# One weight load per expert cut by rows: four transfers of eight rows and one of ninety-six

## The diff under test

In each of jobs 1 to 7 the load with number 10 of 21 is issued as five transfers in place of one: rows 0 to 7, 8 to 15, 16 to 23, 24 to 31, and rows 32 to 127 together. The same bytes go to the same place, and each transfer adds 16 to the semaphore of the place, so the count that TensorE waits for is now the sum over the transfers issued into that place.

```diff
--- before.py
+++ after.py
@@ -72,7 +72,10 @@
 
 
 PLACE_OF = places_in_turn()
-LOADS_BEFORE = [PLACE_OF[:t].count(name) for t, name in enumerate(PLACE_OF)]
+FEW = 8
+FEW_ROWS = 32
+UNEVEN = {MOE_LOADS * job + 10 for job in range(1, EXPERTS)}
+TRANSFERS = [PAIR if name == "split" else FEW_ROWS // FEW + 1 if t in UNEVEN else 1 for t, name in enumerate(PLACE_OF)]
 STORED = EXPERTS - 1
 LIGHT = (1, 4, STORED)
 LIGHT_SLOTS = SLOTS - STRIP
@@ -428,9 +431,9 @@
             return spare if i else hg_flat[:, PAIR * HALF:(PAIR + 1) * HALF]
         return pair_at(place)[:, i, :]
 
-    def landed_at(place, loads):
-
-        return (PAIR * 16 if place == "split" else 16) * loads
+    def landed_at(t):
+
+        return 16 * sum(TRANSFERS[u] for u in range(t + 1) if PLACE_OF[u] == PLACE_OF[t])
 
     def wide(b, rows, groups=GROUPS):
 
@@ -974,7 +977,7 @@
                 assert MOE_PLAN[i] == (kind, s, part)
                 t = MOE_LOADS * job + i // PAIR
                 place = PLACE_OF[t]
-                pe.wait_ge(moe_full[place], landed_at(place, LOADS_BEFORE[t] + 1))
+                pe.wait_ge(moe_full[place], landed_at(t))
                 return piece_at(place, i % PAIR).rearrange("p (i n) -> p i n", i=2)
 
             def up(s, q):
@@ -1090,6 +1093,10 @@
                     for a in range(PAIR):
                         sp.dma_start(piece_at(place, a), piece[:, a].rearrange("p b n -> p (b n)")).then_inc(
                             moe_full[place], 16)
+                elif t in UNEVEN:
+                    for row in range(0, FEW_ROWS, FEW):
+                        sp.dma_start(pair_at(place)[row:row + FEW], piece[row:row + FEW]).then_inc(moe_full[place], 16)
+                    sp.dma_start(pair_at(place)[FEW_ROWS:], piece[FEW_ROWS:]).then_inc(moe_full[place], 16)
                 else:
                     sp.dma_start(pair_at(place), piece).then_inc(moe_full[place], 16)
                 if e and job < EXPERTS and i == len(FIRST_PLACES) - 1:
```

## The computation

```python
def swiglu(h, w1, w3, w2):
    return (jax.nn.silu(h @ w1) * (h @ w3)) @ w2
...
    gates = jnp.sum(jax.nn.one_hot(top_i, N_EXPERTS, dtype=jnp.float32) * wts[..., None], axis=1).astype(t.dtype)
    out = gates[:, 0:1] * swiglu(t, w1[0], w3[0], w2[0])
    for e in range(1, N_EXPERTS):
        out = out + gates[:, e:e + 1] * swiglu(t, w1[e], w3[e], w2[e])
```

## Where the time went without the edit

| what | value |
|---|---|
| time, median of 3 | 1300.99 us (1300.26 to 1301.08) |
| profiled execution, its own time | 1303.1 us |
| its span | 1301.3 us |
| TensorE busy | 1210.0 us, 93% of the span |
| DMA queue q1, issued by SyncE and ScalarE | 462.85 MB, 86.4% of 16 engines' span |
| chain that ended last, by engine | PE 80%, DMA 15%, DVE 3% |
| landing of a 2 MB expert load into `raw` | 23.3 us after its issue (median) |

### Its profile

The page is one execution under the profiler, slowest core; times in us unless marked ns, Lnnn a source line. Parts: engine busy times, 40 slices in busy tenths (PEclk is TensorE's granted clock), DMA queues, the critical chain, the costliest instruction groups (busy, mean ns, idle before and its releaser), DMA issues.

```text
span 1301.3 us, 39838 instructions
## 1 busy us (share of the span) xinstructions
PE 1210.0 (93%) x18864; PEld 877.2 (67%) x18864; DVE 350.7 (27%) x641; ACT 232.0 (18%) x315; POOL 35.4 (3%) x61
## 2 busy tenths in 40 slices
PE   5999999999989899999999999998789999998765
PEld 4889999999979766655666666665445666665443
DVE  3658664555445521101101100100001011010122
ACT  2434352333333300011000001000000000000001
POOL 1200100000011000000000000000000000000100
PEclk8899999999999899999999999999999999999999
DMA  9957678744567989999999999999999999999993
GB/s 378 378 195 280 276 287 330 289 179 178 176 262 283 411 314 411 405 413 426 415 424 427 425 423 427 425 425 427 424 426 426 423 427 423 426 426 420 426 404 128
DMA packets 44724, 470.65 MB, mean 362 GB/s; under 512 B 5204, under 2 KB 7800, under 8 KB 9608
## 3 DMA queue, kind: packets, MB, share of 16 engines
q1 hardware_dynamic: 42824, 462.85, 86.4%
q0 software_dynamic: 1392, 4.82, 1.0%
q10 hardware_dynamic: 336, 0.34, 0.1%
HBM read 463.92 MB, written 4.06 MB: 360 GB/s over the span
## 4 chain that ended last, share of the span: by engine, by line
PE 80%; DMA 15%; DVE 3%; ACT 1%; issue 1%; POOL 0%; ACTq 0%; SPq 0%; DVEq 0%; POOLq 0%
PE ps L539 79%; DMA raw<-moe_stream 12%; DMA raw<-dense_stream 3%; DVE w_lo L1369 1%; ACT w_hi L1180 1%; PE ps L552 0%; DMA hT<-in_final_g 0%; DVE xT L1488 0%; POOL hT L1121 0%; PE ps L719 0%; PE ps L642 0%; DVE tok L1898 0%; PE ps L962 0%; DVE ada_rows L1414 0%; ACT hT L1197 0%
## 5 line engine op out<-in xcount | busy, mean ns | idle before, releaser
L539 PE MATMUL ps<-raw,hg 128*32 128x256 f32 x8496 | 472.0, 381 | 28.2 <-DMA raw<-moe_stream 28.2
L539 PEld LDWEIGHTS ps<-raw,hg 128*32 128x32 f32 x8496 | 278.6, 110 | 214.2 <-issue 22.5
L539 PE MATMUL ps<-rnd,w_hi 128*128 128x256 f32 x1632 | 299.0, 286 | 5.7 <-DVE rnd L1469 4.2
L539 PEld LDWEIGHTS ps<-rnd,w_hi 128*128 128x128 f32 x1632 | 255.7, 193 | 9.7 <-issue 7.5
L539 PE MATMUL ps<-rnd,w_lo 128*128 128x256 f32 x816 | 231.7, 284 | 0.0
L1825 DVE TENSOR_TENSOR arena<-ps,arena 64x768 f32<-64x768 f32 (+1 forms) x48 | 41.3, 860 | 633.0 <-ACT arena L1292 632.9
L539 PE MATMUL ps<-raw,arena 128*32 128x256 f32 x3488 | 195.1, 379 | 11.9 <-DMA raw<-moe_stream 11.9
L539 PEld LDWEIGHTS ps<-raw,arena 128*32 128x32 f32 x3488 | 114.3, 110 | 87.4 <-issue 9.4
L539 PEld LDWEIGHTS ps<-rnd,w_lo 128*128 128x128 f32 x816 | 157.4, 193 | 0.0
L1369 DVE TENSOR_TENSOR w_lo<-raw,w_hi 128x2048 fp32r<-128x2048 f32 x53 | 121.7, 2301 | 114.9 <-ACT w_hi L1180 114.9
L1292 ACT ACTIVATE arena<-ps 64x768 f32<-64x768 f32 (+1 forms) x56 | 40.5, 723 | 625.5 <-PE ps L539 625.4
(11 more groups left out here) (183 smaller groups left out, 453.0 us busy)
## 6 DMA issues: line engine op xcount, KB each, us to landing
raw<-moe_stream SPq DMA_DIRECT2D x141, 2048.0 KB, 23.3
raw<-dense_stream SPq DMA_DIRECT2D x101, 1024.0 KB, 8.0
arena<-moe_stream SPq DMA_DIRECT2D x23, 2048.0 KB, 22.4
hg<-moe_stream SPq DMA_DIRECT2D x4, 1024.0 KB, 7.8
raw<-moe_stream SPq DMA_DIRECT2D x4, 1024.0 KB, 10.1
y_rows<-arena SPq DMA_DIRECT2D x20, 96.0 KB, 14.7
out<-tok SPq DMA_DIRECT2D x2, 512.0 KB, 3.4
arena<-dft_constants POOLq DMA_DIRECT2D x1, 577.0 KB, 8.3
```

Of the source, the lines that this page charges most:

```text
L539: return pe.matmul(out, lhsT, rhs, start=first, stop=last, **kw)
```

## Measured

Slower: a run takes 7.4% more time than it did.

The kernel became slower: 1396.7 us, median of four runs (1393.29 to 1402.82), against 1301.03 us before. The ratio is 1.0737, with a 95% interval of 1.0714 to 1.0761. The profiled execution spans 1392.1 us, 91 us more than before.

What follows compares the result with a forecast made beforehand. The prediction took the expert weight stream, from about 490 us on, as the bound. Evening out the halves gains 8 to 9 us, against under a microsecond for 28 transfers: sum -8, forecast 1293.0 us, range 1290.0 to 1301.0.

Steps and rivals of the forecast that it cites:

- The stream of weights bounds the end: From about 490 us on, expert weights at 426 GB/s bound the kernel; last load lands at 1285.18 us, then TensorE's chain.
- Eight rows go to eight engines, always the same: In a divided load eight engines carry 10 rows, the others 6, instead of 8 each; 14 rows over seven loads.
- Half of the engines lag, and the change relieves them: At the stream's end one half lags some 17 us; relieved, both end near 1274.5 us, gaining 8 to 9 us.
- The strongest way to the slower side: The half given more rows already lags: its end moves 8.6 us out, to about 1310 us; chance of slower 0.13.
- A row takes 0.62 us wherever it is written, and 28 more transfers cost under a microsecond: In divided loads, a 16 KB row takes 0.62 us at 26.6 GB/s; 28 more transfers cost well under a microsecond.

## Afterwards

### Why the prediction was wrong

The main cause: the change divides a load into transfers of low rows and a transfer of mostly high rows, and until such a load has landed the whole stream of loads runs at about half its throughput for much of the time (215 to 252 GB/s in the low windows of 10 us, against 425). The decisive pair of runs cut the same seven loads, one in each of jobs 1 to 7, into two transfers of 64 rows. With rows 0 to 63 and 64 to 127 the kernel took 1392.4 us; with even and odd rows it took 1300.2 us, the time of the kernel before. The change itself took 1396.7 us.

Point by point:

- **The stream of weights bounds the end.** This held. The last load landed 91 us later and the span grew by 91 us. TensorE's waits for loads into `raw` grew from 40.0 to 101.2 us. About 30 us more are TensorE's own time: it was busy 1240.5 us in place of 1210.0 us, with the same 18864 matmuls. Its granted clock had fallen where it had waited: from 836 to 840 us it read 0.50, after TensorE had been busy for 1.9 of the 8 us before, and 44 matmuls ran there, where 80 ran from 824 to 828 us at 1.00.
- **Eight rows go to eight engines, always the same.** This held as far as the packets could be followed. The 28 new transfers brought 224 small packets more, eight each. In each of the first five divided loads eight series of packets carried 10 rows and eight carried 6, so the four transfers of a load went to the same eight. From the first to the second load the series join best with the same eight; beyond that it is not shown, and neither is which rows an engine had.
- **Half of the engines lag, and the change relieves them.** The lag held. Before, the DMA share stood near 0.5 for some 17 us at the end, and of the 16 counts that arrive on the semaphore of the last load, read as one from each engine, eight came by 1270.4 us and eight from 1282.9 us on. That the change relieves the lagging half is not shown. The plateau at half was gone with ten rows for eight engines and six for the others, and it stayed with 32 and 96 rows, equal for all engines (2 + 6 in each series of the first divided load); but with rows 0 to 63 and 64 to 127, equal for all engines too (4 + 4), it was gone as well (share 0.30 from 1350 to 1360 us). The strongest way to the slower side that the prediction named, that the wrong half is loaded, is not the main cause: the two cuts with equal rows lost 89 and 92 us, and its price of 8.6 us is a tenth of what was lost.
- **A row takes 0.62 us wherever it is written, and 28 more transfers cost under a microsecond.** This is the step that failed. It took the throughput of whole loads, 426 GB/s, for transfers of part of the rows, and so summed -8 us where +96 us was measured. From 808 to 820 us a row took 1.17 us in the median. While a divided load was under way the stream moved 215 to 252 GB/s with a DMA share near 1, from 690 to 710 us and again from 810 to 830 us. Two transfers in place of one were not the cost: the same two blocks of HBM as with 32 and 96 rows, each spread over all 128 rows (so with the weights in another order), took 1300.6 us. Nor was it the eight-row shape: rows 0 to 31 in one transfer and 32 to 127 in another took 1389.9 us. That shape plays a smaller part: with the eight rows written four apart the kernel took 1378.0 us, with eight neighbours written, read in the same way, 1396.6 us.

How the rows cause it is not shown: no trace here names the engine of a packet, or its rows. It is not the number of rows that an engine carries: in the first divided load every series of packets has 4 + 4 rows with lower and upper half (1392.4 us) and with even and odd rows (1300.2 us) alike. Nor do the engines have to be out of step for it: in the changed kernel the 16 counts of the load ahead of the first divided one came within 3.3 us, and 6.7 us were lost all the same. The loss then grew with that spread: 9.5 us at 12.5 us, 11.8 at 21.5 and 13.5 at 28.2. Over the last three it no longer did, 13.3, 10.7 and 10.3 us at spreads of 34.2, 23.4 and 25.6 us.

The size is not explained either. With rows 0 to 63 and 64 to 127 the first divided load lost 5.6 us, when the counts of the load ahead came within 3.8 us. The other six lost 8.3 to 13.7 us, when those counts were 10 to 32 us apart. The low throughput ends when the last engine is through: for the third divided load it began near 800.7 us, when the first engine was free for it, and the last count came at 826.6 us, 25.9 us at 225 GB/s in the mean. Why engines that are so far apart slow all packets for so long stays open.

Where the cut between low and high rows lies makes little difference: at row 64 it cost 92 us, at row 32 it cost 89 us, and the change cost 96 us. It also stays untried whether evening out the halves would pay without this cost.

### What to carry to other kernels

Where a saturated stream of whole-tile loads bounds a kernel, do not price a load that is cut by rows at the stream's throughput per row: try the cut first, and let each transfer write all 128 rows (run here with the weights in another order) or every second row, which both cost nothing here (1300.56 against 1300.60 us, and 1300.2 against 1300.9 us). A plateau of the DMA share at one half near the end went here with eight of the 16 counts of the last load some 17 us behind the other eight, which I read as half of the engines lagging; but the cut that was to even them out cost ten times what it was to gain. A DMA share near 1 did not mean full throughput here: at 0.95 to 1.10 the stream moved 188 to 266 GB/s with lower and upper half, and at 0.99 to 1.02 it moved 418 to 430 GB/s in the same stretch with even and odd rows. Read the GB/s beside it.

### What was not expected of the hardware

- Seven loads of 2 MB among 168, cut into low and high rows, cost 89 to 96 us; the same seven cut into even and odd rows cost 0.0% (interval -0.13% to +0.13%).
- The DMA share stays at 0.95 to 1.10 while the throughput is 188 to 266 GB/s (rows 0 to 63 and 64 to 127, from 800 to 816 us), because a packet of 16 KB takes about 1.2 us in place of 0.61.
- In the kernel before, eight of the 16 counts of the last load came some 17 us behind the other eight; at 566 us all 16 counts of a load came within 3 us.
- An uneven cut (32 and 96 rows, 1389.9 us) and an even one (64 and 64, 1392.4 us) cost the same within their intervals.
